# A mixture of 32 experts on one core: four experts of 32 tokens side by side in the array instead of two of 64

## The chip, the cores and the metric

The kernel runs on one core of one Trainium2 chip. The metric is the device time of one execution in microseconds (us). Each core has five engines that run their own instruction streams and meet at semaphores: TensorE (PE in the rows, its weight loads PEld), VectorE (DVE), ScalarE (ACT), GpSimd (POOL) and SyncE (SP), which here issues the transfers. Transfers run on 16 DMA engines. SBUF is the working memory, PSUM (eight banks) is where TensorE writes.

## The reference, cut to what matters

The program is a chain of blocks over 256 tokens of width 1024, all in float32. The last block, which the change touches, is a mixture of 32 experts in 4 groups of 8. Each token goes to one group and, in it, to the two experts with the highest logits:

```
logits of the group pick one of 4 groups; of its 8 experts the best two are taken
gate = p(group) * softmax(the two logits)
y[token] += gate * ((silu(x @ w_gate[e]) * (x @ w_up[e])) @ w_down[e])     # for its two experts e
w_gate, w_up: [32, 1024, 512]    w_down: [32, 512, 1024]
```

So 512 pairs of token and expert are spread over 32 experts, 16 on average. The weights of one expert are 6 MB, those of all 32 are 192 MB, and every one of them is read whatever the tokens do.

## The kernel before, in words

The program runs its stages one after the other: a modulation stage, two attention mixers, a dense layer, a mixture of 8 wide experts (stage_blocks, family moe1), a hybrid layer, and last the mixture of 32 (stage_mixture, family moe2). Each stage is one or more Blocks; at the end of a Block all engines meet at a barrier (k.close() and the Block's end, rows at L1551 and the like).

Weights come from DRAM as a stream of slots of 1 MB (128 partitions x 2048 floats) into a ring of slots in SBUF. SP issues the load of a slot as soon as the matmuls of the slot that lay there before have counted it as used (Loads.load, L137); TensorE waits for the slot's arrival (Loads.ready, L151). For moe2 the plan in program() says 12 slots a group, a ring of 12, 16 groups (turns).

stage_route computes the logits, picks the experts, and numbers the tokens of every expert (place). It also issues the first 12 loads of moe2 and writes into fullest the number of tokens of the fullest expert.

stage_lanes then works in groups of experts that stand side by side in the columns of the array. m.width (W) is the number of tokens that one expert takes, and lane_plan(W) gives lanes = 128 // W experts a group. With W = C = 64 there are two lanes and 16 groups. In a group TensorE multiplies the tokens gathered for each lane (xg, the stationary operand, 128 x W) with 512 columns of weights: first all gate slots, then all up slots (L1588). It gathers the tokens of the next group (L1571), turns the hidden values (L1598), multiplies with the down slots (L1613), and spreads the result back to the 256 tokens with the gates as weights (L1622). ACT applies silu (L1652), DVE multiplies and copies out of PSUM (L1672 to L1690) and adds into m.acc (L1693). Group 0 is written out and makes the selection and gate tables on the way (pick_rest, gate_slots, gate_turns, gate_out); the other groups are one loop on each engine. The program shows each float32 matmul as one row of the order; the trace has two MATMUL and two LDWEIGHTS records for it.

An expert with more than W tokens is not lost: behind the first pass stand further rounds, each a whole copy of stage_lanes under a condition that every engine tests for itself:

```
for r in range(1, -(-T // m.width)):
    ...
    stage_lanes(k, m, again, None, True, lambda eng: eng.If(fullest > r * m.width))
```

With W = 64 there are three such rounds (L1792 is the test). A round that is not needed still costs its tests, a jump over its body on each engine, and a barrier. add_mixture at the end adds m.acc to the residual (L1823), and one transfer writes the output (L2806).

Of the kernel before, what the change touches and what calls it, by code (L numbers as in the profile page):

```python
# [14 lines left out]
P = 128  # L15
# [3 lines left out]
TT = T // P  # L19
# [7 lines left out]
C = 64  # L27
# [1212 lines left out]

TILE = 32
QUADS = P // TILE
WIDE, NARROW = 512, 384


def block_widths():

    return [QUADS * WIDE] * 16 + [QUADS * NARROW] * 16 + [SLOT] * 14


def stage_blocks(k, m, loads, head, later=False, when=None):
# [26 lines left out]
    with nc.Block() as block:  # L1278
# [16 lines left out]
        def _(pe):  # L1295
# [25 lines left out]
            def project(g, first, banks, width, depth=range(DT)):  # L1321

                for t in depth:
                    w = loads.ready(pe, first + t, g).rearrange("p (i n) -> p i n", i=QUADS)
                    for r in range(R):
                        for i in range(QUADS):
                            mm = nc.tensor.matmul(banks[r][i * TILE:(i + 1) * TILE, 0:width],  # L1327
# [15 lines left out]
            def down(g, j):  # L1343
# [3 lines left out]
                for f2 in range(2):  # L1347
                    i, f = divmod(2 * (j - j0) + f2, parts[c])
                    for r in range(R):
                        for q in range(QUADS):  # L1350
                            mm = nc.tensor.matmul(sum_bank[r][q * TILE:(q + 1) * TILE, :],  # L1351
# [67 lines left out]
        def _(act):  # L1419
            def expert(g):  # L1420
# [10 lines left out]
                r = R - 1  # L1431
                for q in range(QUADS):
                    last = nc.scalar.activation(y[r * TILE:(r + 1) * TILE, q * T:(q + 1) * T],
# [15 lines left out]
        def _(dve):  # L1449
# [14 lines left out]
            def expert(g):  # L1464
# [18 lines left out]
                for r in range(R - 1):  # L1483
                    for q in range(QUADS):
                        last = v.tensor_copy(y[r * TILE:(r + 1) * TILE, q * T:(q + 1) * T],  # L1485
# [35 lines left out]
def lane_plan(width):  # L1521

    lanes = P // width
    depth = 4 // lanes
    return lanes, depth, DT // depth, 4 // depth


def stage_lanes(k, m, loads, nxt, later=False, when=lambda eng: nullcontext()):

    nc = k.nc  # L1530
    S = k.counter
    W = m.width
# [18 lines left out]
    with nc.Block() as block:  # L1551
# [12 lines left out]
        @block.tensor  # L1564
        def _(pe):
            with when(pe):
                def gather(g, half):

                    for i in range(4):
                        for t in range(TT):  # L1570
                            mm = nc.tensor.matmul(gather_bank[half][:, i * P:(i + 1) * P],  # L1571
                                                  m.h_tok[:, t, (4 * half + i) * P:(4 * half + i + 1) * P],
                                                  m.pick[:, t, bass.ds(g * P, P)] if not isinstance(g, int) else
                                                  m.pick[:, t, g * P:(g + 1) * P],
                                                  start=(t == 0), stop=(t == TT - 1))
                    mm.then_inc(*picked.up())

                def group(g, gates=False):
                    pe.wait_ge(*xg_ready.at(g * 2 + 2))
                    for j in range(up_end):  # L1580
                        if gates and j == per_proj:
                            gate_turns(k, m, pe, 0, gate_banks)
                        w = loads.ready(pe, j, g).rearrange("p (t e f) -> p t e f", t=depth, e=lanes)
                        for i in range(depth):
                            t = depth * (j % per_proj) + i
                            for e in range(lanes):
                                own = slice(e * W, (e + 1) * W)
                                mm = nc.tensor.matmul((gate_bank if j < per_proj else up_bank)[own, :], xg[:, t, own],  # L1588
                                                      w[:, i, e, :], start=(t == 0), stop=(t == DT - 1))
                        mm.then_inc(loads.ring.used, 1)  # L1590
                    if gates:
                        gate_turns(k, m, pe, 1, gate_banks)
                        pe.wait_ge(*S("picks_ready").at(2))
                    gather(g + 1, 0)

                    pe.wait_ge(*hidden_ready.at(g + 1))
                    for f in range(4):
                        mm = nc.tensor.transpose(flip_bank[:, f * P:(f + 1) * P], hidden[:, f * P:(f + 1) * P],  # L1598
                                                 k.t("ident"))
                    mm.then_inc(*flip_done.up())  # L1600
                    gather(g + 1, 1)

                    pe.wait_ge(*flip_out.at(g + 1))
                    if gates:
                        pe.wait_ge(*S("turn_out").at(8))
                    for j in range(2 * per_half):
                        w = loads.ready(pe, up_end + j, g).rearrange("p (t e f) -> p t e f", t=depth, e=lanes)
                        half = j // per_half
                        for i in range(depth):
                            f = depth * (j % per_half) + i  # L1610
                            for e in range(lanes):
                                own = slice(e * W, (e + 1) * W)
                                mm = nc.tensor.matmul(k.bank[half][own, :], turned[:, f, own], w[:, i, e, :],  # L1613
                                                      start=(f == 0), stop=(f == 3))
                        mm.then_inc(loads.ring.used, 1)

                    for q in range(4):
                        if q % 2 == 0:
                            pe.wait_ge(*y_ready.at(g * 2 + (q // 2 + 1)))
                        pe.wait_ge(*acc_done.at(g * 4 + max(q - 1, 0)))  # L1620
                        for i in range(2):
                            mm = nc.tensor.matmul(spread_bank[q % 2][:, i * T:(i + 1) * T],  # L1622
                                                  y[:, (2 * q + i) * P:(2 * q + i + 1) * P],
                                                  m.gate_t[:, g if isinstance(g, int) else bass.ds(g, 1), :],
                                              start=True, stop=True)
                        mm.then_inc(*spread_done.up())

                if later:
                    for t in range(TT):
                        gate_turns(k, m, pe, t, gate_banks)  # L1630
                    pe.wait_ge(*S("turn_out").at(8))
                    pe.wait_ge(*S("picks_ready").at(2))
                else:
                    pe.wait_ge(*S("picks_ready").at(1))
                gather(0, 0)
                gather(0, 1)
                if not later:
                    group(0, True)
                with pe.Fori(first, G) as g:
                    group(g)  # L1640
                picked.count += 2 * (turns - 1)
                spread_done.count += 4 * (turns - 1)
                flip_done.repeat(1, turns)
# [188 lines left out]
HYBRID_RING = 5  # L1832
# [923 lines left out]
def program(nc, dram, out):  # L2756
    with ExitStack() as ctx:
        k = Core(nc, ctx, dram)
        plan = [("ada", ADA_FIRST, RING, 1), ("mix0", 14, RING, 1), ("dense", 42, RING, 1), ("mix1", 14, RING, 1),
                ("hybrid", 31, HYBRID_RING, 1), ("moe2", 12, 12, 16)]  # L2760
        loads = {}
        for name, n, ring, turns in plan:
            if RUN is None or name in RUN:
# [29 lines left out]
        with ExitStack() as stage:  # L2793
            m = Mixture(k, stage, "moe1", 8, 96, "router1", 8, False)
# [3 lines left out]
            stage_hybrid(k, loads["hybrid"], after("hybrid"), norms["moe2"])  # L2798
        if "moe2" in loads:
            with ExitStack() as stage:  # L2800
                m = Mixture(k, stage, "moe2", 32, C, "router2", 36, True)
                stage_mixture(k, m, k.v("norm2"), None, loads["moe2"], after("moe2"), None, norms["moe2"])
        with nc.Block() as block:
            @block.sync
# [32 lines left out]
def lane_slots(gate, up, down, width):  # L2837

    E, _, F = gate.shape
    lanes, depth, per_proj, per_half = lane_plan(width)  # L2840
    n = E // lanes
    g, u = (w.reshape(n, lanes, per_proj, depth, P, F).transpose(0, 2, 4, 3, 1, 5).reshape(n, per_proj, P, SLOT)
            for w in (gate, up))
    d = down.reshape(n, lanes, per_half, depth, P, 2, 512).transpose(0, 5, 2, 4, 3, 1, 6)\
        .reshape(n, 2 * per_half, P, SLOT)
    return [(kind[group], i) for group in range(n) for kind in (g, u, d) for i in range(kind.shape[1])]
# [132 lines left out]
def more_parts(x, add, parts):  # L2979
    w = slots_of(x["w_in_2"][0])  # L2980
    add(w[[U_TILES[n] // 2 for n in range(0, NU, 2)] + list(range(NU // 2, len(w)))])
    add(x["w_attn_out_2"][0].reshape(1, 2, P, D).transpose(0, 2, 1, 3).reshape(1, P, SLOT))
    add(x["w_rwkv_out_2"][0].reshape(4, P, 2, 512).transpose(2, 1, 0, 3).reshape(2, P, SLOT))
    add(slots_of(x["w_out_2"][0]))

    parts.extend(lane_slots(x["w_gate_2"][0], x["w_up_2"][0], x["w_down_2"][0], C))


def more_arrays(x):
# [14 lines left out]
```

## Time and profile before

| what | value |
|---|---|
| time, median of 3 runs | 2692.66 us (2687.58, 2692.66, 2695.09) |
| time of the profiled execution | 2689.6 us |
| its span, first to last instruction | 2687.7 us |
| mean granted clock of TensorE | 0.961 |
| TensorE busy | 2464.2 us (92% of the span) |
| read from HBM | 716.21 MB |

The span is the time between the core's first and last instruction in the profile; 1.9 us lie around it. Busy time is a union of the records of an engine. The granted clock is 1 for 2.4 GHz and 0.5 for 1.2 GHz. The stage of the change runs from 2173 us, when its first load is issued, to 2680 us, when the sum into the residual begins.

### The profile page before, as it was taken

How to read it: one execution, taken by the hardware profiler on the slowest of the kernel's cores; microseconds unless marked ns; L12 is line 12 of the kernel's file. 1: busy time of each engine (PE TensorE's matmuls, PEld its weight loads, DVE VectorE, ACT ScalarE, POOL GpSimd, SP SyncE). 2: the span in 40 equal slices, each digit the busy share in tenths (PEclk: the TensorE clock that was granted, in tenths of full speed). 3: DMA queues.
4: the chain of work that ended last, by engine and by line, in shares of the span. 5: the costliest groups of instructions: out<-in, count | busy, mean ns of one | idle time of the engine just before them, and what ended most of it. 6: DMA issues, size and time to landing. Idle time of an engine off the chain costs nothing. (4 is left out here: it accounts for less than half of the span.)

```text
span 2687.7 us, 49792 instructions
## 1 busy us (share of the span) xinstructions
PE 2464.2 (92%) x22580; PEld 1543.8 (57%) x22580; DVE 801.6 (30%) x1386; ACT 287.5 (11%) x609; POOL 15.0 (1%) x12
## 2 busy tenths in 40 slices
PE   4679999986799999999999999699999689999996
PEld 3548888874645354444535354488789564444443
DVE  5672322327311011111011011246465342222222
ACT  1131000003200000000000000133222010000000
POOL 0100000000000000000000000000000000000000
PEclk8889999997899999999999999899999889999998
DMA  8517555700589999999999999233300069999995
GB/s 355 219 56 297 229 219 225 297 2 1 219 305 373 358 381 361 352 369 364 373 362 373 358 380 361 93 126 131 124 18 4 19 268 401 422 422 422 422 422 236
DMA packets 104665, 720.38 MB, mean 268 GB/s; under 512 B 11888, under 2 KB 12560, under 8 KB 29712
## 3 DMA queue, kind: packets, MB, share of 16 engines
q1 hardware_dynamic: 104464, 717.34, 67.4%
q8 instruction: 170, 2.79, 0.4%
q14 instruction: 31, 0.25, 0.0%
HBM read 716.21 MB, written 1.05 MB: 267 GB/s over the span
## 5 line engine op out<-in xcount | busy, mean ns | idle before, releaser
L1327 PE MATMUL bank<-ring,moe_xg 128*32 128x512 f32 (+1 forms) x6144 | 582.3, 539 | 6.1 <-DVE moe_acc L1460 5.5
L1327 PEld LDWEIGHTS bank<-ring,moe_xg 128*32 128x32 f32 x6144 | 197.7, 110 | 378.2 <-issue 367.9
L1351 PE MATMUL bank<-ring,moe_turned 128*32 128x256 f32 x5376 | 296.1, 379 | 0.0
L1351 PEld LDWEIGHTS bank<-ring,moe_turned 128*32 128x32 f32 x5376 | 172.3, 110 | 116.1 <-issue 4.4
L1588 PE MATMUL bank<-ring,moe_shared 128*64 128x512 f32 x1024 | 223.5, 594 | 0.8 <-DVE moe_shared L1672 0.8
L1005 PE MATMUL bank<-h_chan,ring 128*128 128x256 f32 x896 | 198.0, 382 | 3.8 <-ACT h_chan L449 3.8
L1005 PEld LDWEIGHTS bank<-h_chan,ring 128*128 128x128 f32 x896 | 171.9, 192 | 27.9 <-issue 4.1
L1992 PE MATMUL bank<-h_chan,ring 128*128 128x256 f32 x672 | 149.7, 383 | 4.9 <-DVE h_chan L2100 4.9
L1588 PEld LDWEIGHTS bank<-ring,moe_shared 128*64 128x64 f32 x1024 | 72.0, 137 | 142.6 <-issue 141.6
L1472 DVE TENSOR_TENSOR moe_hidden<-moe_silu,bank 128x512 f32<-128x512 f32 (+1 forms) x48 | 26.9, 616 | 399.1 <-PE bank L1327 399.1
L1992 PEld LDWEIGHTS bank<-h_chan,ring 128*128 128x128 f32 x672 | 128.2, 192 | 26.8 <-issue 9.5
L524 PE MATMUL bank<-h_chan,ring 128*128 128x256 f32 x384 | 93.0, 408 | 27.6 <-ACT h_chan L449 15.9
L1613 PE MATMUL bank<-ring,moe_turned 128*64 128x512 f32 x512 | 113.4, 595 | 0.0
L524 PEld LDWEIGHTS bank<-h_chan,ring 128*128 128x128 f32 x384 | 78.8, 207 | 41.8 <-issue 16.6
L990 PE MATMUL bank<-dense_hidden,ring 128*128 128x256 f32 x448 | 98.8, 379 | 0.0
L990 PEld LDWEIGHTS bank<-dense_hidden,ring 128*128 128x128 f32 x448 | 85.1, 190 | 11.6
L1485 DVE COPY moe_y<-bank 32x256 f32<-32x256 f32 x64 | 26.8, 419 | 209.7 <-PE bank L1351 209.0
L1571 PEld LDWEIGHTS bank<-moe_pick,moe_h_tok 128*128 128x128 f32 x544 | 65.6, 198 | 14.5 <-issue 12.2
L1425 ACT ACTIVATE moe_silu<-bank 128x512 f32<-128x512 f32 (+1 forms) x48 | 22.6, 545 | 478.7 <-PE bank L1327 478.7
L1613 PEld LDWEIGHTS bank<-ring,moe_turned 128*64 128x64 f32 x512 | 35.3, 137 | 65.9 <-issue 64.0
L1571 PE MATMUL bank<-moe_pick,moe_h_tok 128*128 (+1 forms) x544 | 70.1, 284 | 2.2 <-DVE moe_pick L1183 2.2
L1682 DVE TENSOR_TENSOR moe_hidden<-moe_silu,bank 128x512 f32<-128x512 f32 x16 | 11.0, 689 | 204.1 <-PE bank L1588 204.1
(378 smaller groups left out, 2299.4 us busy)
## 6 DMA issues: line engine op xcount, KB each, us to landing
ring<-stream SPq DMA_DIRECT2D x313, 1024.0 KB, 13.6
ring<-wide SPq DMA_DIRECT2D x240, 1024.0 KB, 7.2
ring<-wide SPq DMA_DIRECT2D x128, 768.0 KB, 6.2
ada_slots<-stream SPq DMA_DIRECT2D x28, 1024.0 KB, 7.1
x_chan<-xT SPq DMA_DIRECT2D x1, 1024.0 KB, 15.2
ring<-lora SPq DMA_DIRECT2D x1, 1024.0 KB, 6.6
out<-x_chan SPq DMA_DIRECT2D x1, 1024.0 KB, 3.9
hyb_work<-dilated SPq DMA_DIRECT2D x1, 768.0 KB, 9.0
```

Of the source, the lines that this page charges most:

```text
L524: mm = nc.tensor.matmul(b[:, 0:T], w[:, t, m * P:(m + 1) * P], k.hT[:, t, :], start=(t == 0), stop=(t == DT - 1))
L990: mm = nc.tensor.matmul(k.bank[t // 2][:, (t % 2) * T:(t % 2) * T + T], w[:, f, t * P:(t + 1) * P], hidden[:, c % 2, f, :], start=(c == 0 ...
L1005: mm = nc.tensor.matmul(b[:, f * T:(f + 1) * T], w[:, t, f * P:(f + 1) * P], k.hT[:, t, :], start=(t == 0), stop=(t == DT - 1))
L1327: mm = nc.tensor.matmul(banks[r][i * TILE:(i + 1) * TILE, 0:width], xg[:, t, r * TILE:(r + 1) * TILE], w[:, i, :], start=(t == 0), stop=(t ...
L1351: mm = nc.tensor.matmul(sum_bank[r][q * TILE:(q + 1) * TILE, :], turned[:, r, 4 * c + f, i * TILE:(i + 1) * TILE], w[:, f2, q * T:(q + 1) ...
L1425: nc.scalar.activation(silu[:, r, 0:span[c]], gate_bank[r][:, 0:span[c]], ACT.Silu)\
L1472: v.tensor_tensor(hidden[:, r, 0:span[c]], silu[:, r, 0:span[c]], up_bank[r][:, 0:span[c]], ALU.mult).then_inc(*hidden_ready.up())
L1485: last = v.tensor_copy(y[r * TILE:(r + 1) * TILE, q * T:(q + 1) * T], sum_bank[r][q * TILE:(q + 1) * TILE, :])
L1571: mm = nc.tensor.matmul(gather_bank[half][:, i * P:(i + 1) * P], m.h_tok[:, t, (4 * half + i) * P:(4 * half + i + 1) * P], m.pick[:, t, ba ...
L1588: mm = nc.tensor.matmul((gate_bank if j < per_proj else up_bank)[own, :], xg[:, t, own], w[:, i, e, :], start=(t == 0), stop=(t == DT - 1))
L1613: mm = nc.tensor.matmul(k.bank[half][own, :], turned[:, f, own], w[:, i, e, :], start=(f == 0), stop=(f == 3))
L1992: mm = nc.tensor.matmul(b[:, 0:T], lhsT, rhs, start=(t == 0), stop=(t == DT - 1))
```

## The change

The width of an expert's slice becomes 32 tokens (QUAD_SLOTS) instead of 64. By lane_plan there are then four lanes of 32 columns, 8 groups of four experts, and 24 slots a group: a slot holds one block of 128 input rows for four experts instead of two blocks for two. The ring stays at 12 slots, so a group passes through it twice. The host lays the weights out accordingly (lane_slots). Since 256 tokens are 8 times 32, seven conditional rounds stand behind the first pass instead of three. The two waits for the turned gates count the copies that there now are (4, formerly 8).

```diff
+QUAD_SLOTS = 32
...
                     if gates:
-                        pe.wait_ge(*S("turn_out").at(8))
+                        pe.wait_ge(*S("turn_out").at(TT * (m.experts * W // P // 4)))
...
-                ("hybrid", 31, HYBRID_RING, 1), ("moe2", 12, 12, 16)]
+                ("hybrid", 31, HYBRID_RING, 1), ("moe2", 24, 12, 8)]
...
-                m = Mixture(k, stage, "moe2", 32, C, "router2", 36, True)
+                m = Mixture(k, stage, "moe2", 32, QUAD_SLOTS, "router2", 36, True)
...
-    parts.extend(lane_slots(x["w_gate_2"][0], x["w_up_2"][0], x["w_down_2"][0], C))
+    parts.extend(lane_slots(x["w_gate_2"][0], x["w_up_2"][0], x["w_down_2"][0], QUAD_SLOTS))
```

All lines behind the first added one are numbered one higher in the changed kernel (L1588 becomes L1589). The order of TensorE's instructions in group 0 of moe2, before (x is the number of matmuls that follow each other, then the size of the result):

```order
L1571 MATMUL bank<-moe_pick,moe_h_tok 128x128 x16
L1588 MATMUL bank<-ring,moe_shared 64x512 x16
L1219 MATMUL bank<-tab_sb,h_chan 128x128 x16
L1588 MATMUL bank<-ring,moe_shared 64x512 x16
L1219 MATMUL bank<-tab_sb,h_chan 128x128 x16
L1571 MATMUL bank<-moe_pick,moe_h_tok 128x128 x8
L1598 MATMUL bank<-tab_sb,moe_hidden 128x128 x4
L1571 MATMUL bank<-moe_pick,moe_h_tok 128x128 x8
L1613 MATMUL bank<-ring,moe_turned 64x512 x16
L1622 MATMUL bank<-moe_gate_t,moe_shared 128x256 x8
```

and the same place in the changed kernel:

```order
L1572 MATMUL bank<-moe_pick,moe_h_tok 128x128 x16
L1589 MATMUL bank<-ring,moe_shared 32x512 x32
L1219 MATMUL bank<-tab_sb,h_chan 128x128 x8
L1589 MATMUL bank<-ring,moe_shared 32x512 x32
L1219 MATMUL bank<-tab_sb,h_chan 128x128 x8
L1572 MATMUL bank<-moe_pick,moe_h_tok 128x128 x8
L1599 MATMUL bank<-tab_sb,moe_hidden 128x128 x4
L1572 MATMUL bank<-moe_pick,moe_h_tok 128x128 x8
L1614 MATMUL bank<-ring,moe_turned 32x512 x32
L1623 MATMUL bank<-moe_gate_t,moe_shared 128x256 x8
```

A group has twice as many matmuls on the slots, each with half the rows in its result; gathers, turns and spreads of a group are as many as before, for half as many groups; the turns of the gates (L1219) are half as many.

TensorE again, from the end of the first pass into the first conditional round, before:

```order
L1639 COMPARE_AND_BRANCH
L1551 UNCONDITIONAL_BRANCH
L1785 TENSOR_LOAD moe_fullest_int
L1564 UNCONDITIONAL_BRANCH
L1792 COMPARE_AND_BRANCH
L1219 MATMUL bank<-tab_sb,h_chan 128x128 x32
L1571 MATMUL bank<-moe_pick,moe_h_tok 128x128 x16
```

and in the changed kernel:

```order
L1640 COMPARE_AND_BRANCH
L1552 UNCONDITIONAL_BRANCH
L1786 TENSOR_LOAD moe_fullest_int
L1565 UNCONDITIONAL_BRANCH
L1793 COMPARE_AND_BRANCH
L1219 MATMUL bank<-tab_sb,h_chan 128x128 x16
L1572 MATMUL bank<-moe_pick,moe_h_tok 128x128 x16
```

The row of the test (L1792, now L1793) with a round's body behind it stands three times in TensorE's order before and seven times now. A body has 124 matmuls before and 156 now.

## Rows read from the trace of the kernel before

**Rows 1.** The page: busy time, then the span in 40 slices.

```profile
PE 2464.2 (92%) x22580; PEld 1543.8 (57%) x22580; DVE 801.6 (30%) x1386; ACT 287.5 (11%) x609; POOL 15.0 (1%) x12
...
PE   4679999986799999999999999699999689999996
...
DMA  8517555700589999999999999233300069999995
GB/s 355 219 56 297 229 219 225 297 2 1 219 305 373 358 381 361 352 369 364 373 362 373 358 380 361 93 126 131 124 18 4 19 268 401 422 422 422 422 422 236
```

**Rows 2.** Stretches of moe2: busy time by engine, granted clock, DMA.

```profile
core 0: us, PE busy (x) PEld busy (x) DVE busy (x) ACT busy (x) POOL busy (x), PEclk, DMA share, GB/s
2178.00:2187.00 9.00, 6.70 (x33) 6.46 (x32) 6.92 (x27) 3.65 (x5) 0.00 (x0) 0.65 1.01 421
2187.00:2197.00 10.00, 6.37 (x29) 6.23 (x30) 4.20 (x24) 1.69 (x3) 0.00 (x0) 0.53 1.01 422
2260.00:2320.00 60.00, 60.00 (x306) 28.46 (x307) 15.21 (x23) 1.19 (x2) 0.00 (x0) 1.00 1.01 422
2560.00:2620.00 60.00, 60.00 (x308) 27.91 (x306) 13.63 (x20) 1.19 (x2) 0.00 (x0) 1.00 1.01 422
```

**Rows 3.** Loads by window (2260:2320, 2440:2500, 2560:2620, 2634:2658): KB, median us to landing.

```profile
ring<-stream SPq DMA_DIRECT2D x24, 1024.0 KB, 12.0
...
ring<-stream SPq DMA_DIRECT2D x25, 1024.0 KB, 17.2
...
ring<-stream SPq DMA_DIRECT2D x26, 1024.0 KB, 21.1
...
ring<-stream SPq DMA_DIRECT2D x1, 1024.0 KB, 23.3
```

**Rows 4.** PE's waits and groups in moe2, whole span.

```profile
L1588 PE MATMUL bank<-ring,moe_shared 128*64 128x512 f32 x1024 | 223.5, 594 | 0.8 <-DVE moe_shared L1672 0.8
L1613 PE MATMUL bank<-ring,moe_turned 128*64 128x512 f32 x512 | 113.4, 595 | 0.0
```

**Rows 5.** Timeline of PE's last group, then of DVE behind it.

```profile
2622.88 2.05 PE L1571 MATMUL bank<-moe_pick,moe_h_tok 128*128 x16
...
2651.83 2.05 PE L1571 MATMUL bank<-moe_pick,moe_h_tok 128*128 x16
2653.72 0.60 PE L1598 MATMUL bank<-tab_sb,moe_hidden 128*128 128x128 f32 x4
2654.16 1.95 PE L1571 MATMUL bank<-moe_pick,moe_h_tok 128*128 x16
2656.04 7.09 PE L1613 MATMUL bank<-ring,moe_turned 128*64 128x512 f32 x32
2663.05 3.91 PE L1622 MATMUL bank<-moe_gate_t,moe_shared 128*128 x16
...
2667.00 0.69 DVE L1693 TENSOR_TENSOR moe_acc<-bank,moe_acc 128x512 f32<-128x512 f32 x1 [0.18 <-PE bank L1622]
2680.43 2.77 DVE L1823 TENSOR_TENSOR x_chan<-moe_acc,x_chan 128x256 f32<-128x256 f32 x8 [12.74 <-PEq L1551]
```

**Rows 6.** Stage moe1 by shape, window 770:1700: PE on 32-column tiles.

```profile
L1327 PE MATMUL bank<-ring,moe_xg 128*32 128x512 f32 x2863 | 310.4, 592 | 5.5 <-DVE moe_acc L1460 5.5
```

**Rows 7.** Loads of moe2: durations min/median/max in ns, first and last start.

```profile
L137 SPq DMA_DIRECT2D ring<-stream x192: 328/333/2271, 2173.0 to 2634.4; - x192
```

**Rows 8.** Window 2205:2260, what the DMA queues moved.

```profile
DMA packets 2986, 21.81 MB, mean 397 GB/s; under 512 B 327, under 2 KB 327, under 8 KB 327
```

**Rows 9.** Stretch of moe1 with PE wholly on four lanes of 512 columns.

```profile
1024.00:1036.00 12.00, 12.00 (x127) 4.36 (x120) 1.91 (x4) 0.00 (x0) 0.00 (x0) 1.00 1.02 410
```

**Rows 10.** A stretch early in the span with PE 42% busy: granted clock.

```profile
231.90:238.70 6.80, 2.87 (x9) 1.81 (x8) 4.75 (x9) 3.11 (x8) 0.00 (x0) 0.75 0.78 261
```

**Rows 11.** Timeline of PE: a gather at the low clock, one at full.

```profile
2192.98 6.19 PE L1571 MATMUL bank<-moe_pick,moe_h_tok 128*128 128x128 f32 x32 [2.23 <-DVE moe_pick L1183]
...
2217.68 1.95 PE L1571 MATMUL bank<-moe_pick,moe_h_tok 128*128 128x128 f32 x16
```

**Rows 12.** The tests of the skipped rounds, moe2 and moe1: ns min/median/max.

```profile
L1792 ACTq COMPARE_BRANCH  x3: 45/45/45, 2668.3 to 2675.6; - x3
L1792 DVEq COMPARE_BRANCH  x3: 56/56/63, 2668.4 to 2675.7; - x3
L1792 PEldq COMPARE_BRANCH  x3: 2887/3487/4291, 2668.5 to 2675.7; - x3
L1792 SPq COMPARE_BRANCH  x3: 45/50/53, 2668.6 to 2675.6; - x3
...
L1774 PEldq COMPARE_BRANCH  x2: 3834/4228/4621, 1718.9 to 1723.1; - x2
```

More of the change, by code:

```diff
@@ L1630, in _ @@
                         gate_turns(k, m, pe, t, gate_banks)
-                    pe.wait_ge(*S("turn_out").at(8))
+                    pe.wait_ge(*S("turn_out").at(TT * (m.experts * W // P // 4)))
                     pe.wait_ge(*S("picks_ready").at(2))
```

## The prediction

> **What bounds the kernel now.** The page comes first [rows 1]: TensorE is busy 92% of the span, which invites the thought that halving its work in the last stage must pay. But in the last eight slices, which are moe2, the DMA line shows 9 as well, at 422 GB/s, the highest rate that holds for long anywhere in the span. So two things run at their limit there, and the page doesn't say which one sets the time.
>
> Three views decide it. The stretches [rows 2] show 422 GB/s early and late in the stage with TensorE busy for all of each 60 us, and the same 421 and 422 just before the expert matmuls begin, when TensorE has some 30 records in 10 us. The transfer rate doesn't follow TensorE: it is what this stream of loads delivers. The issue view [rows 3] shows what the two do to each other: the median load waits 12.0 us from issue to landing early in the stage, then 17.2, then 21.1, and the last one 23.3. A load is issued when a slot is freed, so loads are asked for faster than they land, and the queue grows until the stage ends. Last, the groups [rows 4] show that TensorE never waited for a load: its idle time in front of the expert matmuls is 0.8 us. The ring's lead of 12 slots and the growing queue absorb the difference. TensorE is the bound of moe2, but by a hair: one group takes 28.95 us, from a gather at 2622.88 to the same gather at 2651.83 [rows 5], which is 2.41 us a slot. One slot of 1.0486 MB at 422 GB/s takes 2.485 us. If the stage were longer, it would be bound by DMA already.
>
> **The change part by part.**
>
> TensorE's work. Two lanes of 64 columns cost 223.5 us for 1024 records, 0.218 each [rows 4]. Four lanes of 32 with the same 512 columns stand in moe1: 310.4 us for 2863 records, 0.108 each [rows 6]. A slot in the changed kernel is four matmuls, eight records, 0.87 us; it was 1.75. A group is 24 slots, 20.8 us, and what stands beside them once a group: two gathers, the turn, the spread, 2.05 + 0.60 + 1.95 + 3.91 = 8.5 us [rows 5]. That is 29.3 us for four experts, where 28.95 us went to two, so the stage's TensorE work falls from 463 us to 235. DVE and ACT have half as many groups, with as much in each. None of this comes off the time, since a group's 24 slots take 24 x 2.485 = 59.6 us to arrive. TensorE will wait for every slot.
>
> The stream of loads. All 192 slots, 201.3 MB, stay. The first is issued at 2173.0 and the last at 2634.4 [rows 7]; the last lands 23.3 us later [rows 3], at 2657.7. What the change can gain here is only the time when the queue ran short. That happened once, early: in 2205 to 2260 the rate was 397 GB/s, 21.81 MB where 422 would have moved 23.2 [rows 8], a loss of 3.3 us. With a slot freed every 0.87 us the first 12 slots are given back faster than they land and the queue stays full. So the last landing comes at 2654.4: -3.3 us. At worst four lanes slow the transfers: in a stretch of moe1 that is nothing but four lanes of 512 columns the rate was 410 GB/s [rows 9]. If that held for the 35% of the time in which they run (0.87 of 2.485 us), a slot takes 2.511 us and about 180 slots 4.6 us more, which turns -3.3 into +1.3. I take -3.3, since 421 to 422 GB/s appear in moe2 beside both a lightly and a fully used TensorE.
>
> The tail. Before, DVE ends 10.0 us behind the last landing, at 2667.7, because TensorE lags behind the loads; the stretch from the end of the last down matmul (2663.13) to DVE's end is 4.56 us of it [rows 5]. After, TensorE waits for the last slot, then needs 0.87 us for it and the same 4.56: 5.5 us. TensorE's clock may be low by then: with TensorE 42% busy a stretch had a granted clock of 0.75 [rows 10], half of it at each level, and the slots keep it 35% busy. At the low level (1.2 GHz) a gather of 32 records took 6.19 us where 16 take 1.95 at 2.4 GHz [rows 11], at most twice as long. With matmul and spread doubled the tail is 10.3 us. I take 7.0, nearer the full clock because the spread keeps TensorE busy: -3.0 us, bounds -4.5 and +0.3.
>
> The rounds. None ran before: DVE waits 12.74 us between m.acc and the residual, for TensorE's barriers [rows 5], and in it stand three tests. ACT, DVE and SP pass theirs in about 50 ns; TensorE's jump over the body takes 2.9, 3.5 and 4.3 us [rows 12]. From the first test (2668.5) to the residual (2680.43) that is 3.98 us a round, 0.42 of it the barrier. Nothing hides it: no load is left, and all engines wait. Four more rounds cost 15.9 us. The least is 4 x (2.89 + 0.42) = 13.2. The most is by moe1's longest jump, 4 x (4.62 + 0.42) = 20.2. A body grows from 124 to 156 matmuls; the jumps fetch the code behind it either way, so I take the mean.
>
> Costed at nothing: the tables of group 0 (half as wide on DVE, half as many turns on TensorE) and SP's 12 more written-out loads lie under the stream; their cover is a queue of some 11 loads, 27 us deep, and without it they would cost a few us once. A group's 8.5 us without slots lie there too. The new wait counts wait for the same thing.
>
> The sum: -3.3 - 3.0 + 15.9 = **+9.6 us**; all bounds at their best give +5.4, all at their worst +21.8. Against the profiled execution, 2689.6 us with 1.9 us around its span, that is 2699.2; its time lies 3.1 us under the median of the three runs, from which the sum would be 2702.3. I predict 2701 us, between them.
>
> **The rivals.** Something that a measurement of this kernel can tell from no change is about 0.3%, 8.1 us.
>
> *The stream gets faster and the kernel with it.* If TensorE's reading of SBUF is what holds the loads to 422 GB/s, they speed up once it stands idle 65% of the time. Each 0.01 us a slot is worth 1.8 us over the 180 slots behind the head. It decides from 2.387 us a slot (439 GB/s): then 17.7 us come off and the sum is -8.1, 2683 us. For it: no row shows the stream beside an idle TensorE for long. Against it: the 421 and 422 GB/s beside few matmuls [rows 2]. The Trainium skill's page "DMA: Bandwidth & Descriptors" (Specifications) puts the fabric's ceiling at 435 GB/s; at that rate, by an estimate from the page, a slot would take 2.41 us and the sum would be -3.8 us, no change that can be told. No stretch shown here reaches it.
>
> *Four lanes slow the stream.* At 410 GB/s throughout [rows 9], a slot takes 2.557 us and 180 slots 13.0 us more: +22.6, 2714 us. For it: no slice of moe1 reaches 422 [rows 1]. Against it: the lanes will run a third of the time, and moe1's rate is also what TensorE asks for there.
>
> *TensorE at the low clock becomes the bound.* Twice 29.3 us is 58.7 us a group, just under the 59.6; with 2 us of waits between its steps it is over, and eight groups lose 9 us: +19, 2710 us. Against it: a TensorE that lags is busy without a pause, and where it was the clock was 1.00 [rows 2]. The Trainium skill ("TensorE: Matmul & The Clock Gate", HAM oscillation) describes just such a kernel, whose waits for loads lower the clock again and again; moe2 before cannot show it, since TensorE never waits there.
>
> *A round runs.* Over 32 tokens in one expert would read the 201 MB once more, some 500 us. Counted with the reference's own routing on its inputs, the fullest expert has 26.
>
> **How the numbers follow.** The forecast holds 0.78, and its range is 2694 to 2713; its centre is 1.5 us above the 8.1, so 0.50 of it counts as slower and 0.28 as no change. The faster stream gets 0.11, 0.07 of it beyond 0.3% and 0.04 short of it. Slowed stream 0.07, low clock 0.03, a round that runs 0.01: all slower. Together slower 0.61, no change 0.32, faster 0.07. The range 2692 to 2716 leaves out most of the faster stream and the end of the slower ones.
>
> **What the profile after would show.** If I am right: idle time of TensorE in front of L1589 and L1614 put down to ring<-stream, some 30 us of each 59.6; loads landing 25 to 27 us after issue all through the stage, at 422 GB/s; the last landing near 2654, the last sum on DVE near 2661; seven tests of 2.9 to 4.6 us on TensorE at L1793 and a wait of 28 to 29 us in front of L1824; a span near 2697. The stream is wrong if the rate in 2260 to 2600 is off 422 by more than 5; the rounds are wrong if a test takes under 2 us; the tail is wrong if DVE ends more than 10 us behind the last landing. Were TensorE without waits for loads, the whole reading of who bounds moe2 would be wrong, and the time lower by far more.

## The result and the profile after

| what | before | after |
|---|---|---|
| time, median | 2692.66 us (2687.58 to 2695.09, 5 runs) | 2705.65 us (2704.03 to 2707.77, 5 runs) |
| ratio to before, 95% interval | | 1.0052 [1.0037, 1.0067] |
| span of the profiled execution | 2687.7 us | 2703.8 us |
| mean granted clock of TensorE | 0.961 | 0.918 |

The changed kernel is slower by half a per cent: 14 us by the ratio, 13.0 between the medians. TensorE does less and the kernel takes longer. The page of the changed kernel, busy time and the lines over the span, against [rows 1]:

```profile
PE 2336.8 (86%) x22148; PEld 1430.8 (53%) x22148; DVE 743.1 (27%) x1306; ACT 280.7 (10%) x597; POOL 15.0 (1%) x12
...
PE   4779999986799999999999999799999787766773
...
PEclk8889999997899999999999999799999887888776
DMA  8517555700589999999999999133200079999993
GB/s 354 217 63 285 222 218 232 292 6 1 218 310 373 358 379 364 353 368 370 363 362 378 355 372 373 58 136 132 106 19 4 19 330 421 422 422 422 422 422 139
```

In moe2, the last eight slices, TensorE's digits fall from 9 to 6 and 7 and its clock with them, while the rate of the transfers stays at 421 to 422 GB/s in the six full slices. The last slice falls from 236 to 139 GB/s: a larger part of it has no transfers at all. The stretches say the same in numbers (the columns are those of [rows 2]):

```profile
2205.00:2260.00 55.00, 43.57 (x316) 15.85 (x312) 10.49 (x15) 2.73 (x5) 0.00 (x0) 0.87 1.01 421
2260.00:2320.00 60.00, 44.65 (x252) 12.63 (x244) 6.82 (x10) 0.60 (x1) 0.00 (x0) 0.75 1.01 422
...
2560.00:2620.00 60.00, 44.51 (x248) 12.96 (x252) 6.82 (x10) 0.60 (x1) 0.00 (x0) 0.73 1.01 422
```

The first answers to [rows 8]: the 397 GB/s of the early stretch are 421 now. The granted clock of 0.73 to 0.75 means that TensorE spends about half of the stretch at its low level (1.2 GHz). Who waits for whom has turned round, as the groups of the stage show against [rows 4] (columns: busy time, mean ns, idle time before and its releasers):

```profile
L1589 PE MATMUL bank<-ring,moe_shared 128*32 128x512 f32 x1024 | 179.6, 801 | 84.7 <-DMA ring<-stream 83.9 <-DVE moe_shared L1673 0.8
L1614 PE MATMUL bank<-ring,moe_turned 128*32 128x512 f32 x512 | 81.1, 734 | 42.1 <-DMA ring<-stream 42.1
...
L1589 PEld LDWEIGHTS bank<-ring,moe_shared 128*32 128x32 f32 x1024 | 25.1, 122 | 230.1 <-DMA ring<-stream 213.4 <-issue 15.6 <-DVE moe_shared L1673 1.0
```

Before the change TensorE waited 0.8 us in front of these matmuls, and never for a load; now it waits 126.0 us there for ring<-stream (83.9 + 42.1). Its weight loads at L1589, which run ahead of the matmuls, stand 213.4 us for it. The issues of loads, in 2440 to 2500, 2560 to 2620 and 2630 to 2632, against [rows 3], and under them all 192 loads, against [rows 7]:

```profile
ring<-stream SPq DMA_DIRECT2D x25, 1024.0 KB, 26.8
...
ring<-stream SPq DMA_DIRECT2D x25, 1024.0 KB, 26.5
...
ring<-stream SPq DMA_DIRECT2D x2, 1024.0 KB, 26.0
```

```profile
L137 SPq DMA_DIRECT2D ring<-stream x192: 327/1917/4919, 2176.1 to 2630.9; - x192
```

A load lands 26 to 27 us after its issue all through the stage instead of 12 to 23: the queue is full from early on. The timeline has three slots in the middle of the stage, and then the end, against [rows 5]:

```profile
2376.28 1.94 PE L1589 MATMUL bank<-ring,moe_shared 128*32 128x512 f32 x8 [1.41 <-DMA ring<-stream]
2378.77 1.93 PE L1589 MATMUL bank<-ring,moe_shared 128*32 128x512 f32 x8 [0.56 <-DMA ring<-stream]
...
2383.75 1.07 PE L1589 MATMUL bank<-ring,moe_shared 128*32 128x512 f32 x8 [0.76 <-DMA ring<-stream]
...
2657.03 1.07 PE L1614 MATMUL bank<-ring,moe_turned 128*32 128x512 f32 x8 [0.85 <-DMA ring<-stream]
2658.02 3.91 PE L1623 MATMUL bank<-moe_gate_t,moe_shared 128*128 x16
...
2661.97 0.69 DVE L1694 TENSOR_TENSOR moe_acc<-bank,moe_acc 128x512 f32<-128x512 f32 x1 [0.17 <-PE bank L1623]
2696.47 2.78 DVE L1824 TENSOR_TENSOR x_chan<-moe_acc,x_chan 128x256 f32<-128x256 f32 x8 [33.80 <-PEq L1552]
```

A slot takes TensorE 1.07 us at the full clock (granted 1.00 from 2383.75 to 2386) and 1.94 at the low one (granted 0.50 from 2376.28 to 2381.2), and the next lands 2.49 us behind it either way, so the low clock costs nothing here. The last row is where the kernel loses: DVE stands 33.80 us in front of the residual, where it stood 12.74. What lies in that wait is the source view of the test, against [rows 12]:

```profile
L1793 ACTq COMPARE_BRANCH  x7: 45/45/45, 2663.3 to 2691.7; - x7
L1793 DVEq COMPARE_BRANCH  x7: 56/56/63, 2663.3 to 2691.7; - x7
L1793 PEldq COMPARE_BRANCH  x7: 3368/4356/4830, 2663.4 to 2691.8; - x7
L1793 SPq COMPARE_BRANCH  x7: 45/45/53, 2663.6 to 2691.7; - x7
```

Seven tests on TensorE of 3.4 to 4.8 us, one after the other.

Term by term, from the rows of both kernels (last landing before 2634.4 + 23.3 = 2657.7, after 2630.9 + 26.0 = 2656.9; DVE's last sum ends at 2667.69 and 2662.66):

| stretch | before | after | difference | predicted |
|---|---|---|---|---|
| start of the span to the first load of moe2 | 2173.0 | 2176.1 | +3.1 | 0 |
| first load to last landing | 484.7 | 480.8 | -3.9 | -3.3 |
| last landing to DVE's last sum | 10.0 | 5.8 | -4.2 | -3.0 |
| wait in front of the residual | 12.7 | 33.8 | +21.1 | +15.9 |
| sum | | | +16.1 | +9.6 |

The sum is the difference of the spans, 2703.8 - 2687.7.

### The profile page after: what moved, and what is told of

It reads as the page before. It is cut to its first block and busy times, and to the rows that moved or that the text cites. A ratio compares the mean times of both kernels' runs of the same rounds, so it can differ in the third digit from the quotient of the medians.

```text
span 2703.8 us, 48600 instructions
## 1 busy us (share of the span) xinstructions
PE 2336.8 (86%) x22148; PEld 1430.8 (53%) x22148; DVE 743.1 (27%) x1306; ACT 280.7 (10%) x597; POOL 15.0 (1%) x12
## 5 line engine op out<-in xcount | busy, mean ns | idle before, releaser
L1589 PE MATMUL bank<-ring,moe_shared 128*32 128x512 f32 x1024 | 179.6, 801 | 84.7 <-DMA ring<-stream 83.9
L1005 PE MATMUL bank<-h_chan,ring 128*128 128x256 f32 x896 | 198.0, 383 | 3.8 <-ACT h_chan L449 3.8
L1993 PE MATMUL bank<-h_chan,ring 128*128 128x256 f32 x672 | 150.0, 384 | 4.9 <-DVE h_chan L2101 4.9
L1589 PEld LDWEIGHTS bank<-ring,moe_shared 128*32 128x32 f32 x1024 | 25.1, 122 | 230.1 <-DMA ring<-stream 213.4
L1614 PE MATMUL bank<-ring,moe_turned 128*32 128x512 f32 x512 | 81.1, 734 | 42.1 <-DMA ring<-stream 42.1
L524 PE MATMUL bank<-h_chan,ring 128*128 128x256 f32 x384 | 94.3, 413 | 26.5 <-ACT h_chan L449 15.6
L1683 DVE TENSOR_TENSOR moe_hidden<-moe_silu,bank 128x512 f32<-128x512 f32 x8 | 5.5, 688 | 255.3 <-PE bank L1589 255.3
L295 DVE CUSTOM_DVE_ANT_0 ada_product<-ada_slots,ada_c 128x1024 f32<-128x1024 f32 x56 | 68.5, 1223 | 1.5
L759 PE MATMUL bank<-h_chan,ring 128*128 128x256 f32 x256 | 60.2, 393 | 7.3 <-DVE h_chan L737 7.3
L1021 DVE TENSOR_TENSOR dense_hidden<-dense_silu,bank 128x512 f32<-128x512 f32 x14 | 9.6, 688 | 203.7 <-PE bank L1005 203.7
```

The lines of the kernel that those rows point to most:

```text
L295: mul = k.nc.vector.tensor_tensor_reduce(product, w[:, i * D:(i + 1) * D], c_row, 1.0, 0.0, ALU.mult, ALU.add, accum_out=k.mod[:, l, at:at ...
L524: mm = nc.tensor.matmul(b[:, 0:T], w[:, t, m * P:(m + 1) * P], k.hT[:, t, :], start=(t == 0), stop=(t == DT - 1))
L759: mm = k.nc.tensor.matmul(b[:, 0:T], w[:, t, (n % 2) * P:(n % 2) * P + P], src[:, t, :], start=(t == 0), stop=(t == kt - 1))
L1005: mm = nc.tensor.matmul(b[:, f * T:(f + 1) * T], w[:, t, f * P:(f + 1) * P], k.hT[:, t, :], start=(t == 0), stop=(t == DT - 1))
L1993: mm = nc.tensor.matmul(b[:, 0:T], lhsT, rhs, start=(t == 0), stop=(t == DT - 1))
```

## The experiments

The theory: the loads bound moe2 after the change, so narrower slices give back only the time in which the queue ran short and a shorter tail, and four more skipped rounds, whose price is TensorE's jump, cost more than that. Against it stand three rivals: the first pass itself got slower (the low clock, or four lanes beside the stream); the price of a round is SP's or another engine's; or any taken branch on TensorE costs this much, whatever stands behind it.

**Three rounds with the changed kernel.** The rounds are counted as before; with this input none runs, and four that the program would need for a fuller expert are left out.

```diff
-    for r in range(1, -(-T // m.width)):
+    for r in range(1, 4):
```

> The changed kernel with three conditional rounds in place of seven (tokens of an expert beyond 128 would be left out; here no expert has more than 26). Theory A, the skipped rounds are what costs: four rounds at the 4.72 us that one took in the changed kernel (33.06 us for seven, first test to the residual) come off, 18.9 us: a span near 2685 us, a ratio to the kernel before near 0.998, the wait in front of L1824 near 15 us. If a round costs only the 3.98 us of the kernel before, 16 us come off. Rival B, the four-lane first pass is what costs, TensorE waiting for every load at a low clock: the time stays at or above that of the kernel before, 2692 us or more, since the rounds would then give back less than the 13 us that were lost.

Measured: 2684.58 us against 2689.20, ratio 0.9984 [0.9974, 0.9993]. The residual in its timeline:

```profile
2674.12 2.77 DVE L1824 TENSOR_TENSOR x_chan<-moe_acc,x_chan 128x256 f32<-128x256 f32 x8 [14.43 <-PEq L1552]
```

Without the four rounds the narrow slices are a small gain. The rival of a slower first pass falls. The wait is 14.43 us where three rounds cost 12.74 before, so a round of the changed kernel is some 0.6 us dearer than one of the kernel before. By the profiles, stream and tail less these dearer rounds give 8.1 - 1.7 = 6.4 us; the measured gain is 4.6 us between the medians, and the interval of the ratio, 1.9 to 7.0 us, holds both.

**Seven rounds with the kernel before.** Two lanes of 64 as they were, and four rounds more that are never taken.

```diff
-    for r in range(1, -(-T // m.width)):
+    for r in range(1, 8):
...
-        stage_lanes(k, m, again, None, True, lambda eng: eng.If(fullest > r * m.width))
+        stage_lanes(k, m, again, None, True, lambda eng: eng.If(fullest > min(r, 3) * m.width))
```

> The kernel before with seven conditional rounds in place of three (the last four are never taken). Theory A with the length of a round's body deciding what a jump takes: the bodies are those of before, so four more rounds at 3.98 us cost 15.9 us, a ratio near 1.0059, jumps of TensorE at 2.9 to 4.3 us. If it is the number of rounds that makes a jump longer: seven at 4.72 us, 21 us more, a ratio near 1.008. Rival B: the rounds are nearly free, ratio within 1.002.

Measured: 2707.82 us, ratio 1.0064 [1.0048, 1.0080]. The residual and the tests:

```profile
2699.16 1.10 DVE L1823 TENSOR_TENSOR x_chan<-moe_acc,x_chan 128x256 f32<-128x256 f32 x3 [30.64 <-PEq L1551]
```

```profile
L1792 PEldq COMPARE_BRANCH  x7: 2622/4287/4468, 2669.3 to 2694.4; - x7
```

Four rounds alone, with nothing else changed, make the kernel before as slow as the changed one: 30.64 - 12.74 = 17.9 us. That is 4.5 us for each added round, more than the 3.98 that I took from the first three; the jumps reach from 2.6 to 4.5 us where 2.9 to 4.3 were expected. The time's interval holds both values that were expected; the waits tell them apart, 30.64 us here against 33.80 with the longer bodies.

**A shorter round on SP.** In the rounds SP's written-out loads are 12 again.

```diff
+                    short = copy.copy(loads)
+                    short.n, short.turns = 12, 16
```

> The changed kernel; in the seven conditional rounds alone SyncE's loop issues 12 loads a turn in 16 turns, in place of 24 in 8, so that its body there is as short as before; TensorE's body stays at 156 matmuls. If SyncE's longer body, fetched at the same time, is what makes TensorE's jumps longer (4.36 us in the middle, 3.49 before): jumps near 3.5 us and 5 us off the changed kernel, ratio near 1.003. If it is TensorE's own longer body: no change to the changed kernel, ratio near 1.005.

Measured: 2704.32 us, ratio 1.0053 [1.0039, 1.0067], and a wait of 34.6 us in front of the residual. TensorE's tests:

```profile
L1802 PEldq COMPARE_BRANCH  x7: 3728/4376/4773, 2662.0 to 2690.9; - x7
```

SP's part of a round is not what costs. That it is not ACT's or DVE's either is read from the rows and was not tested by an edit: their tests take 45 to 63 ns, and the wait in front of the residual ends on TensorE (its releaser in the rows is "<-PEq").

**One test around all rounds.** If the fullest expert fits the first pass, all seven rounds are jumped over at once; otherwise each tests as before. (The memset puts work of GpSimd under the condition.)

```diff
+    with nc.If(fullest > m.width):
+        nc.gpsimd.memset(m.mark[:, 7:8], 0.0)
         for r in range(1, -(-T // m.width)):
```

> The changed kernel with one test around all seven rounds, so that one jump and no barrier of a round stands between the first pass and the residual. Theory A: 33.1 us become 4 to 5.5, some 28 us come off the changed kernel: 2677 us, ratio to the kernel before near 0.9945. If a jump takes longer the more code it passes: less comes off, 20 us for a jump of 13 us. Rival B: the time stays at or above the kernel before.

Measured: 2675.91 us, ratio 0.9945 [0.9929, 0.9960]. TensorE's test, and the residual:

```profile
L1805 PEldq COMPARE_BRANCH  x1: 3796/3796/3796, 2663.5 to 2663.5; - x1
```

```profile
2666.80 2.77 DVE L1826 TENSOR_TENSOR x_chan<-moe_acc,x_chan 128x256 f32<-128x256 f32 x8 [4.05 <-issue]
```

TensorE's one jump over seven bodies takes 3.80 us, no more than a jump over one. So the length jumped over isn't the price; the number of jumps for which all engines wait is. The 4.05 us in front of the residual are something else: no barrier stands between this test and DVE's sum, and the sum starts at 2666.80, before TensorE's jump ends at 2667.3. DVE stands still by itself, 3.3 us behind its own test of 63 ns, for nothing that the profile shows ("<-issue").

**Rounds with next to nothing in them.** Each round is a test on TensorE with one transpose behind it.

```diff
-        stage_lanes(k, m, again, None, True, lambda eng: eng.If(fullest > r * m.width))
+        with nc.Block() as block:
+            @block.tensor
+            def _(pe):
+                with pe.If(fullest > r * m.width):
+                    nc.tensor.transpose(k.bank[2][:, 0:P], m.hidden[:, 0:P], k.t("ident"))
```

> The changed kernel, but the body of each of the seven rounds is one transpose on TensorE behind the same test, and the other engines have no test in it; the rounds themselves are left out (none runs on these inputs). A (the price is the fetch of the code behind a long body, which TensorE has to wait for; the one jump over all seven bodies was as dear as a jump over one): with the code behind the jump already at hand a test takes under 1 us, a round about 1 us with its barrier, and DVE waits some 8 us instead of 33.8 before the residual; about 2680 us, 0.996 of the kernel before. B (any branch taken on TensorE costs 4.3 us): the wait stays at 33 us and the time at 1.005.

Measured: 2673.79 us, ratio 0.9938 [0.9924, 0.9953]. Its tests, and the residual:

```profile
L1793 PEldq COMPARE_BRANCH  x7: 202/202/210, 2658.0 to 2661.6; - x7
```

```profile
2662.18 2.77 DVE L1825 TENSOR_TENSOR x_chan<-moe_acc,x_chan 128x256 f32<-128x256 f32 x8 [4.91 <-PEq L1790]
```

A taken branch on TensorE takes 202 ns when little stands behind it, and a round 0.6 us with its barrier; the wait is 4.91 us, less than the 8 expected. The 4.3 us are therefore not the branch but what a long body brings with it. (The run takes the other engines' bodies away as well; that the time is spent on TensorE is what its own rows show.) The trace shows what goes with it. Besides the kernel's own queue there are two DMA queues of the kind "instruction". In the changed kernel's first jump (2663.4 to 2667.1, 3.37 us), and then in its second (2667.2 to 2671.9, 4.37 us), they moved (columns: packets, MB, share of 16 engines):

```profile
q8 instruction: 1, 0.02, 1.6%
q14 instruction: 1, 0.01, 0.8%
...
q8 instruction: 2, 0.03, 3.9%
q14 instruction: 2, 0.02, 1.1%
```

and over all seven rounds of it, 2663 to 2696.4:

```profile
q8 instruction: 13, 0.21, 3.6%
```

That is 16 KB a packet. Read jump by jump over the three rounds of the kernel before, the seven of it and the seven of the changed kernel, the jumps of 2.6 to 3.9 us have one such packet in them, six of them, and those of 4.3 us and more have two, eleven of them, without an exception. The twenty jumps of these rounds in four further profiles (the changed kernel with three rounds, with the shorter SP and with half the bytes, the kernel before with half the bytes) fall the same way: five with one packet, 2.7 to 3.7 us, and fifteen with two, 4.3 to 4.9. In all four profiles of the changed kernel's body the first jump has one packet and every later one two. With the tiny rounds there is none. The Trainium skill's page "Runtime: NRT & Kernel Launch" (Instruction fetch mechanics) says that an engine's code is fetched ahead in blocks of 16 KB, in sequence only, and that a taken branch whose target lies outside the blocks at hand stands still until the target's block is fetched. The traces agree for q8: 16 KB a packet, and a jump without one that takes 0.2 us. On q14 a packet has 8 KB, and the jumps don't go by their number. That it is TensorE's code in q8 is argued from the agreement in time, since the trace doesn't name the engine of a packet.

**Half the bytes, changed kernel and kernel before.** Every load of moe2 moves the first half of its slot; the other half of the weights is what the ring held, so that part of the computation is another one.

```diff
-        sp.dma_start(self.ring.slots[p], self.ring.stream[at + self.skipped]).then_inc(self.ring.arrived[p], 16)
+        cols = slice(0, self.cols)
+        sp.dma_start(self.ring.slots[p][:, cols], self.ring.stream[at + self.skipped][:, cols])\
+            .then_inc(self.ring.arrived[p], 16)
...
+                loads["moe2"].cols = SLOT // 2
```

> The changed kernel, but every load of moe2 moves only the first half of its slot (0.5 MB); the other half of the weights is what lay in the ring, so the result of this stage is another one and only the time is of use. A (the loads bound moe2 after the change): a group takes its 24 slots in 29.8 us, or TensorE's 29.3 us where the queue never runs short, instead of 59.6; eight groups give 2475 to 2490 us. B (TensorE, at the low clock, bounds moe2 after the change): the time stays within 15 us of 2704.

> The kernel before, with the same halved loads in moe2, the same half of the weights left as it was. If TensorE bounds moe2 before, it stays at 28.95 us a group and the time falls by no more than the 3 us lost early in the stage when the queue ran short: 2682 to 2692 us. If the loads bound it, the time falls by far more.

Measured, one execution each: 2491.75 us for the changed kernel, 2693.18 for the kernel before, where the kernel before with all its bytes took 2685.88 to 2694.71 beside them. The changed kernel with half the bytes, a stretch and two gathers one group apart:

```profile
2320.00:2380.00 60.00, 58.28 (x480) 24.44 (x476) 13.64 (x20) 1.19 (x2) 0.00 (x0) 1.00 1.03 410
```

```profile
2309.30 2.05 PE L1574 MATMUL bank<-moe_pick,moe_h_tok 128*128 x16
...
2340.02 2.05 PE L1574 MATMUL bank<-moe_pick,moe_h_tok 128*128 x16
```

and the kernel before with half the bytes, the same views:

```profile
2320.00:2380.00 60.00, 60.00 (x306) 28.70 (x306) 15.22 (x23) 1.19 (x2) 0.00 (x0) 1.00 0.67 217
```

```profile
2307.42 2.05 PE L1573 MATMUL bank<-moe_pick,moe_h_tok 128*128 x16
2309.74 1.95 PE L1573 MATMUL bank<-moe_pick,moe_h_tok 128*128 x16
2336.37 2.05 PE L1573 MATMUL bank<-moe_pick,moe_h_tok 128*128 x16
```

This settles who bounds the stage. The kernel before keeps 28.95 us a group with half the traffic: TensorE bound it. (Its time lies 1 us above the 2682 to 2692 expected; its first load of moe2 went out 2 us later than in the profile of before, at 2175.0.) The changed kernel falls from some 60 to 30.72 us a group and loses 214 us: the loads bound it. The time came out a little above the 2475 to 2490 expected, since half slots came at 410 GB/s and not 422 (24 x 0.524 MB / 410 GB/s = 30.7 us), and with TensorE busy for 58.3 of 60 us the clock is 1.00 again.

**One test in each mixture.** The same condition around moe1's two rounds as well.

```diff
+    with nc.If(fullest > m.width):
+        nc.gpsimd.memset(m.mark[:, 7:8], 0.0)
         for r in range(1, -(-T // m.width)):
             again = Pieces(room, [0, SLOT], ring.arrived, ring.used, k.dram["wide"], block_widths(),
```

> The changed kernel with one test around all seven rounds of moe2, and one around the two rounds of moe1 as well. A (a skipped body costs one jump of 3 to 5 us and 0.4 us of barrier, however long): one jump and barrier less in moe1, -4.6 us against the version with one test in moe2 alone (0.9945): about 2671 us, 0.993 of the kernel before. B (the jump over moe1's two bodies together costs as much as two): 0.9945.

Measured: 2669.29 us, ratio 0.9919 [0.9906, 0.9932], the fastest version tried. TensorE's tests in both mixtures, and the residual of moe1:

```profile
L1807 PEldq COMPARE_BRANCH  x2: 3681/3700/3720, 1721.2 to 2656.2; - x2
```

```profile
1721.82 3.25 DVE L1830 SCALAR_TENSOR_TENSOR x_chan<-moe_acc,mod,x_chan 128x256 f32<-128x256 f32 x8 [1.51 <-issue]
```

The wait was 9.82 us in the changed kernel and is 1.51. The ratio falls by 0.0026 and 0.0019 against the two measurements with one test in moe2 alone (0.9945 and, below, 0.9938), 5 to 7 us where 4.6 were expected. TensorE's jump is no shorter for it: 3.68 us, from 1721.2 to 1724.9, with one packet on q8. But no barrier stands behind it, so DVE's sum, from 1721.82, runs beside the jump.

**One test around the rounds of the kernel before**, beside the changed kernel with one test once more. The edit is the one above, in stage_mixture.

> The kernel before (two lanes of 64, three rounds) with one test around its three rounds. A (the narrow slices by themselves gain only what the stream and the tail gave, 6 to 8 us, and all else is the price of the rounds): DVE's wait in front of the residual falls from 12.74 to about 4 us, -8.7 us, 0.9968 of the kernel before; the changed kernel with one test (0.9945) stays ahead of it by some 6 us. B (one test in place of three is worth more than the jumps, or the narrow slices gain nothing): 0.9945 or less, level with the changed kernel with one test.

> The changed kernel with one test around its seven rounds, once more beside the kernel before with one test around its three, on the same chip: 0.9945 again. A: 6 us (0.23%) below the kernel before with one test. B: level with it.

Measured: 2679.40 us, 0.9961 [0.9947, 0.9976], and 2672.91 us, 0.9938 [0.9925, 0.9952]. TensorE's test, the residual and the output's transfer in the first, and the residual in the second:

```profile
L1804 PEldq COMPARE_BRANCH  x1: 4000/4000/4000, 2668.1 to 2668.1; - x1
...
2668.59 2.77 DVE L1825 TENSOR_TENSOR x_chan<-moe_acc,x_chan 128x256 f32<-128x256 f32 x8 [1.22 <-PEq L1551]
2672.47 0.36 SPq L2808 DMA_DIRECT2D out<-x_chan  x1
```

```profile
2662.48 2.77 DVE L1826 TENSOR_TENSOR x_chan<-moe_acc,x_chan 128x256 f32<-128x256 f32 x8 [3.95 <-issue]
```

With the rounds made cheap in both, the narrow slices lead by 6.5 us in the medians, within the 6 to 8 that stream and tail account for; the two intervals overlap a little, so the lead itself is sure only together with the traces: from the first load to the end of DVE's last sum the first takes 494.8 us (2172.6 to 2667.36), the second 486.5 (2172.0 to 2658.52). The kernel before gains 12.1 us and not the 8.7 expected, though its one jump is as long as any: 4.00 us, from 2668.1 to 2672.1. DVE's sum doesn't wait for it and starts beside it at 2668.59; the output's transfer, behind a barrier that does wait for TensorE, goes out 5.1 us behind the last sum where it was 15.8 (2683.47 - 2667.69).

## Why the prediction was right, and where a size was off

**Who bounds moe2.** Right, and shown by the two kernels with half the bytes. Of the 126.8 us that TensorE of the changed kernel stands in front of the matmuls of L1589 and L1614, 126.0 are for ring<-stream. The prediction put some 30 us of idle time in a group; TensorE was busy 44.65 of 60 us instead of some 29, because at the low clock the same matmuls fill more of the time, and because a slot that starts from a standstill takes 1.07 us at the full clock and not the 0.87 that I took from matmuls in a row.

**The stream, -3.3.** Right: -3.9 from first issue to last landing, with 421 GB/s where 397 had been. The rate stayed at 422 beside a TensorE that works half the time at the low clock, so the rivals of a faster and of a slowed stream both fall. The Trainium skill's 435 GB/s ("DMA: Bandwidth & Descriptors", Specifications) are not reached in any stretch shown here.

**The tail, -3.0.** The mechanism was right and the choice between its bounds too cautious: -4.2. I leaned a third of the way towards the low clock. The spread behind the last slot took 3.91 us, as before, and the last slot 1.07: the full clock, and nearly the bound of -4.5.

**The rounds, +15.9.** This is the mis-sized term: 21.1 us, past the upper bound of 20.2 that I took from moe1's longest jump. I multiplied the mean of three rounds by the four added ones. From the first test to the residual a round takes 4.72 us now ((2696.47 - 2663.4) / 7) instead of 3.98, and the three old ones became dearer as well. Of the 5.2 us in excess, 2.0 are there with the old bodies (17.9 for four rounds in the kernel before with seven), the other 3.2 come with the longer ones (33.80 against 30.64). The sentence in which it went wrong is "the jumps fetch the code behind it either way, so I take the mean": they fetch one block of 16 KB or two, and two are the rule in the changed kernel, 13 packets in seven jumps, where the kernel before had 4 in three. What decides between one and two is not shown.

**The start of the stage, 0.** The profiled execution reached moe2 3.1 us later. That isn't the change: the code ahead is the same, and among the profiles of the experiments that leave it alone moe2's first load went out between 2170.7 (the tiny rounds) and 2176.9 us (the changed kernel with half the bytes). The part of the 16.1 us that is the change is therefore 13.0, and the measured ratio, 14 us with an interval from 10 to 18, agrees.

**The rival of the low clock.** The clock fell as the Trainium skill ("TensorE: Matmul & The Clock Gate", HAM oscillation) would have it for a kernel with waits for its loads, to 0.73 in a stretch. It didn't become the bound: a slot at the low clock takes 1.94 us where the next lands after 2.49. No round ran.

So the forecast of "slower" held, and the time with it, with a tail and a stream that gave back 1.8 us more than forecast against rounds that cost 5.2 more. In part that was luck: the measured stream and tail with the rounds at 15.9 would have left 7.8 us, just under the 8.1 that I took as the least that can be told from no change. The term that I mis-sized is what carried the time past it.

## What to carry to other kernels

Before work is taken from the busiest engine, look whether another resource stands just beneath it: moe2 had 2.41 us of TensorE and 2.485 us of transfers for a slot, so a change that halves the one could win only the edges of the stage. Count the paths that are not taken as well: a condition around a long body cost 3 to 5 us each time on this engine with everything else standing still, and a single test around all of them, which is an edit of two lines, was worth 12 us in the kernel before (2691.54 to 2679.40), about twice the 6.5 us of the narrow slices. Look also at what waits for such a path: the one jump still takes TensorE 4 us, but in the kernel before, with no barrier behind it, most of that ran beside DVE's sum. Where nothing hides a price, size it at its costlier rows, since here the mean of three was below what the next four cost.

## What the runs showed of the hardware that was not expected

- A jump on TensorE has steps: 202 ns with a short body behind it, 2.6 to 4.0 us with one packet of 16 KB on an instruction queue in it, 4.3 to 4.9 us with two, in all runs of moe2's rounds. The record of the same test on ACT, DVE and SP is 45 to 63 ns long throughout.
- A jump over several bodies at once takes TensorE as long as a jump over one: 3.80 and 3.83 us over seven, 4.00 over three, 3.68 over moe1's two, each with one packet on q8. Where no barrier stood behind it, DVE's next sum ran beside it, 1.22 us behind the last one in the kernel before and 1.51 in moe1. In the changed kernel that wait was 3.95 to 4.05 us, some 3.3 of them on DVE itself, behind its test; why there and not in the other two stays open.
- Loads of half a slot ran at 410 GB/s beside a TensorE that is busy 97% of the time, whole ones at 421 to 422 in moe2 as long as enough of them were asked for, beside a TensorE busy 64 to 100% of the time at granted clocks from 0.53 to 1.00.
